# Third mixer: the order of its first two projection units is exchanged (queries first, gates/keys/values second)

### Which function is being tuned?

```python
h = rms_norm(x, attn_norm[l])
proj = h @ w_in[l]
dn_qkv, dn_z, dn_b, dn_a, sq, sk, sv, gate_raw = split_combined(proj)
y_dn = gated_deltanet_branch(dn_qkv, dn_z, dn_b, dn_a, ...)      # dn_b, dn_a: 4 columns each
y_swa = sliding_window_branch(sq, sk, sv, ...)                    # sq: 512 columns, sk and sv: 128 each
...
q = rms_norm(q.reshape(B, S, SWA_HEADS, SWA_HEAD_DIM), q_gain)    # per head of 64
k = rms_norm(k.reshape(B, S, SWA_KV_HEADS, SWA_HEAD_DIM), k_gain)
logits = einsum(q, band(k)) * SWA_HEAD_DIM ** -0.5 + bias         # masked band, then softmax with a sink
```

### What does the change do?

The two units change places in the list of slots and in the mixer's schedule. The queries are now `first_unit` in the first pair of banks, and their side chain (`band_q`: squares, sums, an inverse root, scaling, two groups of transposes) is started before the narrow unit; the chains `bias` and `scalars` start behind the first and behind the second unit, as before by place (`bias` after unit one, `scalars` after the narrow one).

```diff
@@ plan
     ffn("ffn_w_up", 1, 0, FF, "ffn_w_down")
-    unit("w_in_2", 0, cat(r(BA0, BA0 + 8), r(SK0, SK0 + 256)))
     pairs = cat(*[cat(r(64 * h, 64 * h + 64), r(64 * h + 256, 64 * h + 320)) for h in range(4)])
     unit("w_in_2", 0, pairs + SQ0)
+    unit("w_in_2", 0, cat(r(BA0, BA0 + 8), r(SK0, SK0 + 256)))
@@ Schedule.third
-        u = c.u_raw = self.first_unit(m, self.pair_banks(take()))
+        p = take()
+        u = c.u_q = self.first_unit(m, self.pair_banks(p))
         self.add("third_tables", c, m)
+        band_q(u, p)
         self.hiq.append(bias())
+        u = c.u_raw = self.unit(m, self.pair_banks(take()))
         self.add("raw_copy", c, u)
         self.hiq.append(scalars())
-        p = take()
-        u = c.u_q = self.unit(m, self.pair_banks(p))
-        band_q(u, p)
         self.loq.append(self.attention(a, 0, lambda i: {"qT", "kT", "bias"} <= out, lambda: True, finish))
```

### What did one profiled run look like?

One profiled execution on the slowest core, in us unless ns is written; L12 is line 12 of the kernel. 1 busy time (PEld: TensorE's weight loads), 2 busy tenths in 40 slices (PEclk: granted clock), 3 DMA queues, 4 the chain that ended last, 5 costly groups with the idle time before them and its releaser, 6 DMA issues.

```text
span 1348.3 us, 19431 instructions
## 1 busy us (share of the span) xinstructions
PE 1289.1 (96%) x7834; PEld 1123.2 (83%) x7834; DVE 836.1 (62%) x1432; ACT 668.1 (50%) x1086; POOL 172.3 (13%) x228
## 2 busy tenths in 40 slices
PE   6999999998899999999989999999988999999998
PEld 5878788787699999877769999977877877899997
DVE  5475646755367666766566666675778456654443
ACT  5444444444255555555555555565863334544442
POOL 0062204521000000032100000011026000000000
PEclk9999999999699999999999999999999999899999
DMA  6642325322035455453224555446232124355551
GB/s 253 218 158 92 126 94 184 121 103 95 31 126 188 184 184 186 174 187 121 99 94 141 207 188 185 171 170 233 95 125 95 63 94 182 133 185 188 188 188 63
DMA packets 27977, 199.20 MB, mean 148 GB/s; under 512 B 3104, under 2 KB 3120, under 8 KB 4592
## 3 DMA queue, kind: packets, MB, share of 16 engines
q1 hardware_dynamic: 26928, 192.98, 39.6%
q0 software_dynamic: 816, 4.68, 0.9%
q10 hardware_dynamic: 144, 0.30, 0.1%
HBM read 195.33 MB, written 2.62 MB: 147 GB/s over the span
## 4 chain that ended last, share of the span: by engine, by line
PE 87%; DVE 6%; ACT 4%; POOL 2%; issue 1%; DMA 0%; POOLq 0%; DVEq 0%; ACTq 0%
PE ps L1881 30%; PE ps L1863 22%; PE ps L1896 18%; PE ps L1928 4%; PE ps L1955 3%; PE ps L2056 2%; PE ps L1941 2%; DVE wl L1390 2%; ACT wh L1143 1%; PE ps L1916 1%; POOL small L1001 1%; PE ps L1843 1%; DVE arena L1648 1%; POOL arena L1027 1%; ACT arena L1151 1%
## 5 line engine op out<-in xcount | busy, mean ns | idle before, releaser
L1143 ACT ACTIVATE wh<-raw 128x1024 fp32r<-128x1024 f32 (+1 forms) x366 | 374.2, 1050 | 308.6 <-PE ps L1881 187.4
L1390 DVE TENSOR_TENSOR wl<-raw,wh 128x1024 fp32r<-128x1024 f32 (+1 forms) x366 | 439.4, 1226 | 95.5 <-ACT wh L1143 95.5
L1001 POOL TENSOR_TENSOR small<-small,keep 128x16 f32<-128x16 f32 (+2 forms) x36 | 72.3, 2010 | 913.1 <-DVE small L1403 533.2
L1881 PE MATMUL ps<-XH,wh 128*128 128x256 f32 x1152 | 188.9, 287 | 0.0
L1881 PE MATMUL ps<-XL,wh 128*128 128x256 f32 x1152 | 186.3, 284 | 0.0
L1881 PE MATMUL ps<-XH,wl 128*128 128x256 f32 x1152 | 185.9, 284 | 0.0
L1881 PEld LDWEIGHTS ps<-XH,wh 128*128 128x128 f32 x1152 | 162.5, 194 | 5.2 <-issue 3.1
L1881 PEld LDWEIGHTS ps<-XL,wh 128*128 128x128 f32 x1152 | 160.3, 194 | 0.0
L1881 PEld LDWEIGHTS ps<-XH,wl 128*128 128x128 f32 x1152 | 159.8, 193 | 0.0
L1863 PE MATMUL ps<-wh,XL 128*128 128x512 f32 (+1 forms) x496 | 148.3, 402 | 0.3 <-DVE XL L1418 0.3
L1863 PE MATMUL ps<-wh,XH 128*128 128x512 f32 (+1 forms) x496 | 141.0, 406 | 3.6 <-ACT wh L1143 3.5
(11 more groups left out here) (202 smaller groups left out, 1343.1 us busy)
## 6 DMA issues: line engine op xcount, KB each, us to landing
raw<-in_w SPq DMA_DIRECT2D x181, 1024.0 KB, 4.9
scr<-arena POOLq DMA_DIRECT2D x1, 1536.0 KB, 8.6
raw<-in_w SPq DMA_DIRECT2D x2, 528.0 KB, 3.6
x<-in_x SPq DMA_DIRECT2D x2, 512.0 KB, 4.9
arena<-scr POOLq DMA_DIRECT2D x1, 1024.0 KB, 6.4
out<-x SPq DMA_DIRECT2D x2, 512.0 KB, 2.6
arena<-in_c POOLq DMA_DIRECT2D x1, 908.0 KB, 5.1
arena<-in_a POOLq DMA_DIRECT2D x1, 800.0 KB, 4.9
```

The lines of the kernel that those rows point to most:

```text
L1001: return g.tensor_tensor(v, v, K.kt["mhalf"][:, 0:n], ALU.pow)
L1143: s.activation(K.wh[n % RING][:, o], K.raw[n % RAW][:, o], ACT.Copy).then_inc(S["hi"], 1)
L1390: v.tensor_tensor(K.wl[n % RING][:, o], K.raw[n % RAW][:, o], K.wh[n % RING][:, o].bitcast(F32), ALU.subtract).then_inc(S["lo"], 1)
L1881: e = pe.matmul(o, wt[:, j, cols], xa[:, 4 * si + j, :], start=i == 0 and si == 0 and nt % 2 == 0, stop=i == 11 and si == 1, skip_group_ch ...
```

### What were the times without the change?

| what | value |
|---|---|
| time, median of 3 runs | 1349.09 us (1346.86 to 1351.39) |
| the profiled execution: time, span | 1350.08 us, 1348.3 us |
| TensorE matmul busy | 1289.1 us (96%) |
| VectorE, ScalarE, GpSimd busy | 836.1 us (62%), 668.1 us (50%), 172.3 us (13%) |
| chain that ended last, by engine | PE 87%, DVE 6%, ACT 4%, POOL 2% |
| TensorE granted clock, 889 to 909, 909 to 919, 919 to 926, 926 to 970 us | 1.00, 1.00, 0.76, 1.00 |
| TensorE busy in the same stretches | 19.05 of 20, 7.93 of 10, 7.00 of 7, 41.40 of 44 us |

### What was expected?

TensorE, busy in 19.05 of the 20 us from 889 us on, was taken to bound the kernel, its waits adding to the end. The terms -1 + 4.4 - 1 + 1 + 1 gave 4.4 us slower: 1353.5 us, range 1349.6 to 1357.

### What happened to the run time?

New time over old: 1.0033, so close to no change.

| | before | after |
|---|---|---|
| time, median of 8 runs each | 1350.28 us (1346.86 to 1351.39) | 1354.13 us (1351.90 to 1356.75) |
| ratio | 1 | 1.0033, 95% interval 1.0017 to 1.0049 |
| span of the profiled execution | 1348.3 us | 1352.3 us |
| third mixer's first transposes to the end of the span | 454.5 us | 457.6 us |
| VectorE's first work on the scores, after those first transposes | 42.8 us | 46.3 us |

The kernel is 3.85 us (0.29%) slower by the medians; the ratio in the table is that of the means. 1353.5 was forecast.

The account below looks back on a forecast made before the run.

Parts of the forecast that it names:

- The wide first unit: First unit, beside the second tile's normalisation: twice the columns cover 1.5 us of gaps; net gain about 1 us.
- heavier weights ahead of the normalisation: Slots ahead of the normalisation: heavier with the queries first, taking back some 0.4 us of the gain.
- The new wait: Ahead of the queries' transposes: their 8.7 us chain outlasts 36 narrow matmuls of 4.3 us; TensorE stands about 4.4 us.
- The keys' wait: Ahead of the keys' transposes: the wait of 1.73 us moves into the next unit and stays in part; -1 in the sum.
- The first scores: Directly behind the keys' transposes: they wait for the keys' copy, about 1 us.
- The clock: Granted clock, whose drop to 0.76 had cost 1.7 us in 7: a longer stand may cost another 1 us.

Follow-up runs that it names:

- both edits: The kernel after, with the queries' transposes put in 4 pieces later and the bias table's chain entered ahead of the queries' chain: 1352.82 us, ratio 1.0030.

### Why was the prediction right, term by term?

The kernel became 3.85 us slower (1354.13 against 1350.28 us, ratio 1.0033, interval 1.0017 to 1.0049) where 4.4 us was forecast (1353.5 us). The main cause is the one forecast: the side chain that normalises the queries is counted in pieces of TensorE's work but takes a time of its own (8.7 us before, 9.4 after), of which GpSimd's inverse root alone is 3.84 us. Behind it now stands a unit of 264 columns, whose six pieces last 4.3 us, and TensorE stands 5.00 us ahead of the queries' transposes, in both profiles of the kernel after. The 640 matmuls from the mixer's first transposes to the last of the convolution's take 108.20 us and took 103.84, 4.36 us more. Four runs show the cause. With the order of the units unchanged and only the transposes put in too early, TensorE waited 3.9 us there and the kernel took 1355.60 us, no less than with the whole change. With the root taken over a quarter of its columns (the rest left out) it was 1.90 us shorter, and so was the wait; the kernel took 1351.78 us (2.35 us less, though the one execution that was profiled, its slowest, doesn't show it). With a convolution unit between the queries and the narrow unit the wait was gone and the 640 matmuls took 105.5 us (the kernel 1353.23). With the queries still first, but the scaling, its transposes and all that stood behind them moved (the bias work ahead, other banks, the first scores later), they took 103.64 us, as in the kernel before (the kernel 1353.61, for what follows behind them).

The steps, one by one:

- The wide first unit was to win about 1.5 us, by covering the gaps that the narrow one left in the normalisation. It lasts 11.99 us, the narrow one lasted 8.06; at the steady pace (0.91 and 0.48 us for four matmuls) the difference should be 5.16 us and is 3.93. So 1.2 us were won. The 0.4 us for heavier weights ahead of the normalisation couldn't be found: the start of the mixer moves by 3 us between profiles of one kernel, its mean is 893.5 us over four profiles with the narrow unit first and 893.2 over ten with the queries first, and the wait ahead of its first transposes went from 0.17 to 0.35 us.
- The new wait was put at 4.4 us and is 5.0. The chain takes 9.4 us from the end of the queries' unit and not 8.7, because its sums stood behind a low part on VectorE that waited for ScalarE.
- The keys' wait of 1.73 us was to stay in part. It went altogether, with one of 0.3 us behind it: 2.1 us won and not 1.
- The first scores, now directly behind the keys' transposes, were to wait 1 us for the keys' copy. They wait 2.4: two roundings of weights (1.99 us) stand ahead of it in ScalarE's queue. A wait of 0.7 us for the queries' copy went.
- Not foreseen: the bias matmuls stand behind the queries' transposes, so the bias table goes to memory and back later. The store of the table is issued 29.7 us after the mixer's start and not 26.0; VectorE begins on the scores 3.4 us later (46.3 against 42.8 us) and had waited 5.52 us for the table instead of 1.37. The attention's waits on TensorE rose from 1.9 to 3.3 us (2.4 in the second profile); that the table is what raised them is likely but not shown, since no run moved the table alone.
- The clock was to cost another 1 us. From the mixer's start it took 5.2 us and not 6.9: a low stretch between 1000 and 1010 us (0.83) is missing in the kernel after.

Added up: -1.2 + 5.0 - 2.1 + 2.4 - 0.7 + 1.4 - 1.7 = 3.1 us. From the mixer's first transposes to the end the kernel takes 3.1 us longer in the first pair of profiles and 3.2 in the second. That the terms meet it to the tenth is chance: part of the clock's loss lies in waits and is counted twice. The forecast had the largest term and its cause right; that its sum came out so near was luck, because its misses (the bias table, the copy of the keys) had the other sign than those of the clock and of the keys' wait.

What the forecast took for granted is that such a wait is simply added to the end. Taking it away is not as simple. With the transposes put in later it moved to the bias matmuls (3.7 us); with the bias work moved ahead as well it moved to the claim of the queries' banks (2.7 us); with the banks given free it moved into VectorE's queue, where the next weights stood behind the scaling that waits for the root (2.8 us). These kernels took 1353.17, 1352.82 and 1356.82 us. With the scaling moved too, no wait above 0.7 us was left in the first 40 us and the 640 matmuls took what they took before the change; the kernel still took 1353.61 us, with 3.6 us more from there to the end in the profiled execution (1.9 of them a wait for gates, from changed banks). The kernel before gained nothing (1349.49 us, ratio 0.9999, interval 0.9988 to 1.0009) when its own wait of 1.7 us was removed: the bias table came no earlier. VectorE's part of this is what the Trainium skill says on the page PSUM — Partial Sum Buffer, section Engine vs sequencer instructions: the queues of ScalarE, VectorE and GpSimd are strictly first in, first out. The trace agrees: 3.49 us of ready work on weights stood behind a scaling that waited 2.84 us for the root.

The medians hide part of what was won, because they mix executions of different mean clock. Among executions with a mean granted clock of 0.981 to 0.983 the kernel before takes 1350.16 us and the kernel after 1354.13, so the loss of the change isn't the clock's. At the same clock the kernel takes 1350.89 us with the transposes later, 1351.13 with the short root, 1351.24 with the convolution unit between and 1350.86 with the scaling moved too: most of the 4 us come back. These are 2, 7, 4 and 3 executions, chosen afterwards. Where the next weights stood behind the scaling it stays at 1355.22 and 1354.79 us (2 and 4 executions). Of these kernels 4 of 6, 2 of 10, 4 of 8 and 5 of 8 executions had 0.980 or less and took 1352.99 us or more; of the kernel before it was 2 of 61.

What stays open is why the kernels without the wait had the lower clock more often. The kernels meant as repairs lose 8 to 13 us to the clock from the mixer's start in their profiles, the kernel after 5, and no run holds the waits and changes the clock alone. No version here beats the kernel before.

### What carries over to other kernels?

When side chains are placed by pieces of the main engine's work, changing a unit's width changes every delay behind it: price the chain in us (here 8.7 us from the end of the queries' unit) against the pieces that now stand there. Find every consumer of the slow step before moving one of them, also the one that merely stands behind it in an engine's queue or needs its banks. And take from the trace what the next wait would be when one is removed; where it is a transfer that lands no earlier, as the bias table in the kernel before, the removal wins nothing. To judge a repair, time the same work from one landmark to another beside the whole kernel, and compare executions of like clock: here three repairs won 0.5 to 1.0 us by the medians and 2.9 to 3.3 at like clock.

### What did the runs show of the hardware?

- The inverse root on GpSimd (a power with two tensor operands) takes longer with the columns, and the same shape takes one of two times. Of the kernel after's 36 the twelve of 128x1 took 0.55 to 0.56 us; of 128x4 five took 1.01 to 1.05 us and two 1.91; of 128x16 nine took 2.90 us and eight, the queries' among them, 3.81 to 3.84. What makes the difference of 0.9 us isn't shown.
- The granted clock fell behind a wait in some places and not in others: behind the wait of 2.43 us in the kernel after it stayed at 1.00 (930 to 945 us), and behind one of 2.82 us at the same place, with both edits, it was 0.78, a mean of stretches at the levels 2.4 GHz (1.00) and 1.2 GHz (0.50). Two profiles of the kernel before have their low stretches at the same places. Two of the kernel after share one (0.95 in 920 to 930 us of the first, 917 to 927 of the second, 3 us apart as the mixer's start is) and differ in another (1.00 and 0.94 some 50 us behind the mixer's start). The Trainium skill says, on the page TensorE: Matmul & The Clock Gate, section What's actually happening, that the number of matmuls at the low rate while the clock comes up varies from run to run of one kernel; the second stretch of the kernel after agrees, and the kernel before shows no such change.
- The bias table's way to memory and back (1.5 MB out, 1 MB back) has no fixed time: from the issue of the store to the first use it took 16.9 us in the kernel before, 16.6 after, 15.6 with the bias chain first, 19.2 with the keys later in the kernel before and 19.5 with the short root.
- Executions of one kernel spread by 2 to 10 us (1352.06 to 1354.24 with transposes later and bias chain first, 1354.76 to 1364.93 with other banks in addition), as much as the effect itself or more; the stretch from the mixer's first transposes to the end repeated within 0.1 us in two profiles of each of the two kernels.
